# Local attention scores from stacked high and low fp32r parts, with a two-block key ring, instead of native float32 products

**Trace summary.** One profiled execution on the slowest core, in us unless ns is written; L12 is line 12 of the kernel. 1 busy time (PEld: TensorE's weight loads), 2 busy tenths in 40 slices (PEclk: granted clock), 3 DMA queues, 4 the chain that ended last, 5 costly groups with the idle time before them and its releaser, 6 DMA issues. The chain is left out here.

```text
span 3512.8 us, 58258 instructions
## 1 busy us (share of the span) xinstructions
PE 3331.2 (95%) x21917; PEld 2829.4 (81%) x21917; DVE 2148.5 (61%) x4025; ACT 1613.3 (46%) x2481; POOL 622.3 (18%) x801
## 2 busy tenths in 40 slices
PE   7999999999999999999999499999999999999992
PEld 5777777677788778788777399999999999999991
DVE  3555555454698888665555765656555565565556
ACT  3656666453444444454444244444444444444443
POOL 1111101341122222043333101000011111111102
PEclk9999999999999999999999699999999999999996
DMA  7444444457655555666665555555555555555577
GB/s 236 166 134 155 146 139 161 162 192 193 185 173 163 164 159 157 203 226 198 205 206 179 205 188 169 168 167 169 172 164 172 173 173 173 168 166 173 173 251 282
DMA packets 540755, 633.07 MB, mean 180 GB/s; under 512 B 82432, under 2 KB 421984, under 8 KB 540576
## 3 DMA queue, kind: packets, MB, share of 16 engines
q1 hardware_dynamic: 492768, 484.99, 43.4%
q0 software_dynamic: 40944, 135.07, 12.2%
q10 hardware_dynamic: 6864, 10.60, 0.8%
HBM read 504.72 MB, written 125.86 MB: 180 GB/s over the span
## 5 line engine op out<-in xcount | busy, mean ns | idle before, releaser
L2991 DVE TENSOR_TENSOR moe_w_lo<-c_w_raw,moe_w_hi 128x2048 fp32r<-128x2048 f32 x192 | 439.9, 2291 | 366.9 <-ACT moe_w_hi L2905 364.5
L111 PE MATMUL moe_pg<-c_parts,moe_w_hi 128*128 128x320 f32 x2048 | 634.5, 310 | 0.4 <-DVE c_parts L3030 0.4
L113 PE MATMUL moe_pg<-c_parts,moe_w_lo 128*128 128x320 f32 x2048 | 632.8, 309 | 0.0
L112 PE MATMUL moe_pg<-c_parts,moe_w_hi 128*128 128x320 f32 x2048 | 632.7, 309 | 0.0
L2905 ACT CAST moe_w_hi<-c_w_raw 128x2048 fp32r<-128x2048 f32 x192 | 364.5, 1899 | 86.8 <-PE moe_pd L3166 73.0
L111 PEld LDWEIGHTS moe_pg<-c_parts,moe_w_hi 128*128 128x128 f32 x2048 | 384.5, 188 | 2.0 <-DVE c_parts L3030 0.9
L112 PEld LDWEIGHTS moe_pg<-c_parts,moe_w_hi 128*128 128x128 f32 x2048 | 384.5, 188 | 0.6
L113 PEld LDWEIGHTS moe_pg<-c_parts,moe_w_lo 128*128 128x128 f32 x2048 | 384.5, 188 | 0.0
L111 PE MATMUL gla_pd<-c_parts,gla_w_hi 128*128 128x512 f32 x640 | 260.5, 407 | 10.0 <-DVE c_parts L1265 4.6
L113 PE MATMUL gla_pd<-c_parts,gla_w_lo 128*128 128x512 f32 x640 | 253.1, 395 | 0.0
L112 PE MATMUL gla_pd<-c_parts,gla_w_hi 128*128 128x512 f32 x640 | 252.2, 394 | 0.0
(11 more groups left out here) (420 smaller groups left out, 7339.2 us busy)
## 6 DMA issues: line engine op xcount, KB each, us to landing
c_w_raw<-in_w_gate_e_dram SPq DMA_DIRECT2D x64, 1024.0 KB, 4.7
c_w_raw<-in_w_up_e_dram SPq DMA_DIRECT2D x64, 1024.0 KB, 4.8
c_w_raw<-in_w_down_e_dram SPq DMA_DIRECT2D x64, 1024.0 KB, 4.9
c_w_raw<-in_w_in_dram SPq DMA_DIRECT2D x80, 512.0 KB, 4.0
c_w_raw<-in_w_in_dram SPq DMA_DIRECT2D x35, 1024.0 KB
mix_sg<-scratch_gate SPq DMA_DIRECT2D x40, 512.0 KB, 5.6
scratch_gate<-gla_sg POOLq DMA_DIRECT2D x79, 256.0 KB, 2.9
c_h_raw<-scratch_hT SPq DMA_DIRECT2D x33, 512.0 KB, 7.0
```

Of the source, the lines that this page charges most:

```text
L111: pe.matmul(out, w_hi, x_hi, start=start, stop=False)
L112: pe.matmul(out, w_hi, x_lo, start=False, stop=False)
L113: return pe.matmul(out, w_lo, x_hi, start=False, stop=stop)
L2991: dve.tensor_tensor(w_lo[:, m % 2], w_raw[:, m % 2], w_hi[:, m % 2].bitcast(F32), ALU.subtract).then_inc(s_wlo, 1)
```

**Old kernel.**

| what | value |
|---|---|
| median of 3 runs | 3511.55 us (3510.31 to 3513.6) |
| profiled execution | 3514.61 us, span 3512.8 us |
| mean granted TensorE clock | 0.976 |
| TensorE (PE) busy over the span | 3331.2 us, 95% |
| weight loads (PEld) | 2829.4 us, 81% |
| VectorE (DVE) busy | 2148.5 us, 61% |
| ScalarE (ACT) busy | 1613.3 us, 46% |
| GpSimd (POOL) busy | 622.3 us, 18% |

**Computes.**

```
def windowed_gqa(q, k, v, sink):          # L = 128, G = 4
    qb = q.reshape(B, nb, L, N_KV_HEADS, G, HEAD_DIM)
    kw, vw = band(k), band(v)             # blocks before, own, after
    s = jnp.einsum('bnqhgd,bnkhd->bnhgqk', qb, kw).astype(jnp.float32) * (HEAD_DIM ** -0.5)
    s = s - slopes[:, :, None, None] * jnp.abs(dist).astype(jnp.float32)
    s = jnp.where(valid[None, :, None, None], s, -jnp.inf)
    m = jnp.maximum(s.max(-1), sk)        # sk: the sink of each head
    p = jnp.exp(s - m[..., None])
    denom = p.sum(-1) + jnp.exp(sk - m)
    o = jnp.einsum('bnhgqk,bnkhd->bnqhgd', (p / denom[..., None]).astype(v.dtype), vw)
```

**Patch.** Each head's scores now use all 128 rows of TensorE. For a key head, one half of the partitions of `q` holds the rounded (fp32r) query and the other half its low part; `k_hi` holds the rounded key in both halves and `k_lo` its low part in both. Two products, q with `k_hi` and q with `k_lo`, sum to the full score. ScalarE writes the high parts from the PSUM bank (q in two half-partition copies, k in four), and VectorE then subtracts to make the low parts (two operations for q, four for k). A bank of k or q is now free when VectorE is done with it. Keys and values live in a ring of two blocks, so a window that wraps in the ring takes its keys in two runs. q has one buffer instead of two, and GpSimd copies the last tile of each block to `q_last`. The score rows `sc` are double-buffered by step, with the sink column copied in at every step. The plan has 16 instead of 12 steps from block 1, and 6 instead of 10 MID steps in the last block.

```diff
--- before.py
+++ after.py
@@ -423,13 +423,13 @@
     dense = [j for j, (kind, _i, _c) in enumerate(BLOCK_UNITS) if kind not in ("la", "vt")]
     mid, end = {}, {}
     x = 0
-    for b, n in enumerate((16, 12, 16, 16)):
+    for b, n in enumerate((16, 16, 16, 16)):
         slots = [(b, j) for j in dense[6:18]] + [(b + 1, j) for j in dense[1:5]]
         for slot in slots[:n]:
             end[slot] = x
             x += 1
     for i, j in enumerate(dense[6:]):
-        if i < 10:
+        if i < 6:
             mid[NB - 1, j] = x
             x += 1
         end[NB - 1, j] = x
@@ -461,13 +461,13 @@
         wa_raw = soft[:, 3].rearrange("p (d n) -> p d n", d=2)
         ba = M.sb("ba", [P, 2, 2])
 
-        q = M.sb("q", [P, 2, G, BLK])
-        kT = M.sb("kT", [P, T])
-        v = M.sb("v", [P, NT, P])
+        q, q_last = M.sb("q", [P, KV, G, BLK], F32R), M.sb("q_last", [P, KV, G, P], F32R)
+        k_hi, k_lo = M.sb("k_hi", [P, KV, 2 * BLK], F32R), M.sb("k_lo", [P, KV, 2 * BLK], F32R)
+        v = M.sb("v", [P, 2 * TPB, P])
         bias = M.sb("bias", [P, NH, W], BF16)
         sink = M.sb("sink", [P, NH])
         nsink = M.sb("nsink", [P, G, KV])
-        sc = M.sb("sc", [P, NH, W + 1])
+        sc = M.sb("sc", [P, KV, 2, W + 1])
         pr = M.sb("pr", [P, 2, KV, W + 2])
         dist = pr[:, 0, 0, 0:W]
         pT = M.sb("pT", [P, KV, 3, G, P])
@@ -491,6 +491,7 @@
         s_w = K.pa_w
         s_whi, s_wlo = M.sem("w_hi"), M.sem("w_lo")
         s_unit, s_evac = M.sem("unit_done"), M.sem("unit_read")
+        s_qk, s_ql = M.sem("q_or_k_low"), M.sem("q_last_kept")
         s_abs, s_min, s_exp, s_ln, s_lat = M.sem("gate_abs"), M.sem("gate_min"), M.sem("gate_exp"), M.sem("gate_ln"), M.sem("log_gate")
         s_sx, s_silu = M.sem("sigmoid"), M.sem("silu")
         s_st = K.pa_stored = [K.sem(f"stored{i}") for i in range(8)]
@@ -525,6 +526,29 @@
         def evac_no(b, j):
 
             return b * N_ACT + sum(kind in ACT_KINDS for kind, _i, _c in BLOCK_UNITS[:j]) + 1
+
+        def qk_no(b, j):
+
+            return b * 5 + sum(kind in ("k", "q") for kind, _i, _c in BLOCK_UNITS[:j]) + 1
+
+        def heads(n):
+
+            return slice(n * HD, (n + 1) * HD), slice((1 - n) * HD, (2 - n) * HD)
+
+        def k_cols(b):
+
+            return slice((b + 1) % 2 * BLK, ((b + 1) % 2 + 1) * BLK)
+
+        def key_runs(first, end):
+
+            runs = []
+            for t in range(first, end):
+                at = (t + TPB) % (2 * TPB)
+                if runs and runs[-1][1] == at * P:
+                    runs[-1][1] += P
+                else:
+                    runs.append([at * P, (at + 1) * P])
+            return runs
 
         def width(m):
 
@@ -621,8 +645,7 @@
                     act.wait_ge(s_nm, x + 1)
                     wait(act, s_t, x - 1)
                     for n in range(KV):
-                        h = n * G + g
-                        ins = act.activation(pr[:, x % 2, n, at:W + 1], sc[:, h, at:W + 1], ACT.Exp,
+                        ins = act.activation(pr[:, x % 2, n, at:W + 1], sc[:, n, x % 2, at:W + 1], ACT.Exp,
                                              bias=nm[:, t % 2, g, n:n + 1], accum_out=rs[:, t % 2, g, n:n + 1])
                     ins.then_inc(s_p, 1)
 
@@ -644,16 +667,28 @@
                     bank = pu[n % BANKS]
                     act.wait_ge(s_unit, n + 1)
                     if kind == "k":
-                        act.copy(kT[:, b * BLK:(b + 1) * BLK], bank[:]).then_inc(s_evac, 1)
+                        if b >= 2:
+                            act.wait_ge(s_sc, ((b - 1) * TPB + 1) * G)
+                        for n in range(KV):
+                            for rows in heads(n):
+                                ins = act.copy(k_hi[rows, n, k_cols(b)], bank[heads(n)[0], :])
+                        ins.then_inc(s_evac, 1)
                     elif kind == "v":
                         wait(act, s_lat, b)
                         act.copy(vT, bank[:]).then_inc(s_evac, 1)
                     elif kind == "vt":
-                        act.copy(v[:, b * TPB:(b + 1) * TPB].rearrange("p t n -> p (t n)"), bank[:]).then_inc(s_evac, 1)
+                        if b >= 2:
+                            act.wait_ge(s_pv, (b - 1) * TPB + 1)
+                        at = b % 2 * TPB
+                        act.copy(v[:, at:at + TPB].rearrange("p t n -> p (t n)"), bank[:]).then_inc(s_evac, 1)
                     elif kind == "q":
-                        if b >= 2:
-                            act.wait_ge(s_sc, ((b - 1) * TPB) * G)
-                        act.activation(q[:, b % 2, i], bank[:], ACT.Copy, scale=HD ** -0.5).then_inc(s_evac, 1)
+                        if b and i == 0:
+                            act.wait_ge(s_sc, (b * TPB - 1) * G)
+                            act.wait_ge(s_ql, b)
+                        for n in range(KV):
+                            own = heads(n)[0]
+                            ins = act.activation(q[own, n, i], bank[own, :], ACT.Copy, scale=HD ** -0.5)
+                        ins.then_inc(s_evac, 1)
                     elif kind == "l":
                         act.copy(rank[0], bank[2 * RANK:4 * RANK, :]).then_inc(s_g, 1)
                         act.wait_ge(s_gs, b + 1)
@@ -780,17 +815,17 @@
                     ins.then_inc(s_bias, 1)
                     dve.wait_ge(s_c, 144)
                     dve.tensor_scalar(nsink[:].rearrange("p g n -> p n g"), sink[:].rearrange("p (n g) -> p n g", n=KV), -1.0,
-                                      None, ALU.mult)
-                    dve.tensor_copy(sc[:, :, W:W + 1], sink[:].unsqueeze(2)).then_inc(s_bias, 1)
+                                      None, ALU.mult).then_inc(s_bias, 1)
                     dve.wait_ge(s_bias, 2)
 
                 def scores(x):
                     t, g, lo, hi, at = pair(x)
                     dve.wait_ge(s_sc, x + 1)
-                    wait(dve, s_p, x - 3)
+                    wait(dve, s_p, x - 1)
+                    dve.tensor_copy(sc[:, :, x % 2, W:W + 1], sink[:].rearrange("p (n g) -> p n g", n=KV)[:, :, g:g + 1])
                     for n in range(KV):
                         h = n * G + g
-                        ins = dve.tensor_tensor_reduce(sc[:, h, at:W], p_s[n][:, 0:(hi - lo) * P],
+                        ins = dve.tensor_tensor_reduce(sc[:, n, x % 2, at:W], p_s[n][:, 0:(hi - lo) * P],
                                                        bias[:, h, lo * P:hi * P], 1.0, FAR, ALU.add, ALU.max,
                                                        mx[:, t % 2, g, n:n + 1])
                     ins.then_inc(s_s, 1)
@@ -814,6 +849,22 @@
                         ins = dve.tensor_scalar(pr[:, x % 2, n, at:W], pr[:, x % 2, n, at:W], rden[:, t % 2, g, n:n + 1],
                                                 None, ALU.mult)
                     ins.then_inc(s_n, 1)
+
+                def low_unit(b, j):
+
+                    kind, i, _c = BLOCK_UNITS[j]
+                    bank = pu[UNIT_NO["unit", b, j] % BANKS]
+                    dve.wait_ge(s_evac, evac_no(b, j))
+                    for n in range(KV):
+                        own, other = heads(n)
+                        if kind == "k":
+                            for rows in (own, other):
+                                ins = dve.tensor_tensor(k_lo[rows, n, k_cols(b)], bank[own, :],
+                                                        k_hi[own, n, k_cols(b)].bitcast(F32), ALU.subtract)
+                        else:
+                            ins = dve.scalar_tensor_tensor(out=q[other, n, i], in0=bank[own, :], scalar=HD ** -0.5,
+                                                           in1=q[own, n, i].bitcast(F32), op0=ALU.mult, op1=ALU.subtract)
+                    ins.then_inc(s_qk, 1)
 
                 def step(x, m):
                     if x == 0:
@@ -857,6 +908,8 @@
                             step(MID[b, j], None)
                         if j == NU - 1 and b < NB - 1:
                             split_h(b + 1, range(6))
+                        if kind in ("k", "q"):
+                            low_unit(b, j)
                         if kind == "l":
                             dve.wait_ge(s_g, b + 1)
                             dve.tensor_tensor(rank[1], pu[n % BANKS][0:2 * RANK, :], rank[0], ALU.add).then_inc(s_gs, 1)
@@ -953,6 +1006,10 @@
                     for j, (kind, i, _c) in enumerate(BLOCK_UNITS):
                         if (b, j) in MID:
                             step(MID[b, j])
+                        if kind == "l":
+                            pool.wait_ge(s_qk, qk_no(b, j) - 1)
+                            wait(pool, s_sc, b * TPB * G)
+                            pool.tensor_copy(q_last[:], q[:, :, :, (TPB - 1) * P:TPB * P]).then_inc(s_ql, 1)
                         if kind == "gq":
                             pool.wait_ge(s_evac, evac_no(b, j))
```

(22 more changed lines are left out.)

**Predicted.** The prediction took TensorE to bound the projection stage, so only its time and new waits count. From 3511.5 us it took 11.3 for scores and added 9 for bank stalls: 3509 us, range 3501 to 3517.

**Outcome.** The edit hardly moved the run time (+0.32%).

The kernel became slower: 3521.97 us (median of 8 runs, 3518.98 to 3528.14) against 3511.49 us, a ratio of 1.0032 with a 95% interval of 1.0024 to 1.0041. The profiled execution took 3520.98 us (span 3518.9 us).

The account below looks back on a forecast made before the run.

Parts of the forecast that it names:

- TensorE sets the pace of the projection stage, and VectorE has room: Projection stage, 200 to 300 us: TensorE busy for all 100 us, VectorE 55%, ScalarE 62%; only TensorE time and waits count.
- Gain of the score products: Attention steps: four fp32r products take 0.68 us against 0.85; 9.5 us over some 56 steps, 1.8 in 16 edge steps.
- The q bank: After the last q unit: bank held near 2.8 us against 0.60, stalling TensorE 2 us in four of five blocks, 8 us.
- The k bank: After the k unit: four copies and four subtractions, some 5.5 us, just fit under the v unit; 1 us allowed.
- The strongest way to be slower: Through the q units VectorE falls behind, each q bank stalling TensorE 1 to 2 us: about 3525 us; slower had chance 0.09.

**Why the prediction was wrong.**

The main cause: TensorE, which sets the pace of this stage, got about 21.5 us of new waits by the traces, and they use up the whole gain of the scores. Two kinds make up most of them. For 11.4 us TensorE waits for the low parts of q and k, whose making holds the banks: with low parts made without reading the banks (they are then zero) the changed kernel took 3513.4 us in place of 3522.0. And 7.0 us are for adaLN weights in the last block, from which the new plan takes four attention steps: the native-score kernel with the new plan alone took 3517.5 us against 3511.4, and the changed kernel with half of those bytes, which leaves out half of the modulation sums, 3512.6 against 3522.0. With both taken away it took 3502.1, faster than the kernel before. The forecast had allowed 9 us for the first kind and nothing for the second; taking the moved steps as free is the step that failed.

1. **TensorE sets the pace of the projection stage, and VectorE has room: right except in block 0.** TensorE was busy 98.3 of the 100 us from 200 to 300 after the change, and the added VectorE time there (55 to 64 us) brought little standstill by itself: with the same operations reading ScalarE's copies in place of the banks, the waits for low parts went, and 2.3 us of waits until VectorE had read the score buffers stayed. In block 0, where VectorE also prepares tables and weights, it had no room: in the same run TensorE waited 4.5 us there for x rows that VectorE came to late, against 1.2 before.

2. **Gain of the score products, 11.3 us forecast: the mechanism was right, the products' own gain a little smaller, the whole gain larger.** A full step's scores took 0.709 us by the distance from their start to the first transpose, in place of 0.847; four products of 384 columns thus start 0.177 us apart, where 0.17 was forecast. The edge steps' scores went from 0.634 to 0.472. Over all steps that is 9.8 us; the eight steps whose keys wrap in the ring took 0.87 to 0.92 us in place of 0.85. Not forecast was the time around the native products: a median of 0.318 us from the product ahead to the scores before, 0.234 after, and 0.630 to 0.572 us for the six transposes behind them when a unit follows. With these a full step saves 1.795 - 1.515 = 0.28 us and an edge step 1.363 - 1.061 = 0.30; 56 and 16 of them, and a little in the wrapping ones, make about 21 us. This sum is read from the traces, for most steps from others of the same form; no run measured the gain alone.

The Trainium skill (FP8 and Floating Point Precision, TensorE Precision Notes) says that true fp32 takes four passes through the array. Estimated from that page, at one column a cycle of 2.4 GHz, two heads of 384 columns one behind the other would take 1.28 us. The trace shows 0.847, and the measurement decides. The two heads lie on different halves of the rows, and an overlap in part would explain the difference, but no run tests that.

3. **The q bank, a stall of 2 us in four blocks, 8 us: right in mechanism and place, and in the total partly by luck.** TensorE waited 6.2 us ahead of the rank unit (the low-rank gate behind the last q unit) in four blocks (1.93, 1.47, 1.29 and 1.51), less than forecast, and 1.9 ahead of a q unit in block 0, which was not forecast. A half-partition copy took 591 ns where a full one took 597, and a half-partition subtraction 689, so two of each make the chain twice as long as a full-width one, and the bank is held for 2.7 us in place of 0.6.

4. **The k bank, 1 us allowed: too small.** The wait came where it was not looked for: 3.3 us ahead of the transposes of v in block 0. ScalarE had begun to write `k_hi` at 58.6 us, but VectorE, which first made bias tables and the low parts of two sets of weights and waited 1.5 us for ScalarE, began `k_lo` only at 67.3.

5. **The moved steps were not in the sum at all: the step that failed.** The forecast took the new plan, with 16 steps from block 1 and 6 instead of 10 MID steps (steps in the middle of a unit) in the last block, as a shift that costs nothing. With native scores and that plan alone the kernel took 6.1 us more, and its waits for adaLN weights went from 2.8 to 6.9 us. In the last block sixteen of the units are each followed by a modulation product whose 1 MB of weights GpSimd can only ask for when the product before it is done. From that moment the load took 6 to 7.5 us to land when GpSimd asked at once, more when other work of its queue came first. Units with a second step leave about 8.5 to 12 us for this, units without 5 to 9.5 (waits not counted). The worst place in the changed kernel, on GpSimd and TensorE (two timelines of the same stretch):

```profile
768.13 0.74 POOL L1022 DMA_DIRECT2D scratch_gv<-pa_st  x1 [2.96 <-ACT pa_st L705]
774.88 0.80 POOL L959 DMA_DIRECT2D scratch_oa<-pa_oT  x1 [6.01 <-ACT pa_oT L662]
775.67 1.55 POOL L993 DMA_DIRECT2D pa_x<-in_w_ada_dram  x2
```

```profile
770.78 1.07 PE L1135 MATMUL pa_pu<-pa_x,c_cS 128*2 128x64 f32 x64
...
781.63 0.63 PE L1135 MATMUL pa_pu<-pa_x,c_cS 128*2 128x64 f32 x32 [3.20 <-DMA pa_x<-in_w_ada_dram]
```

The buffers were free at 771.8 us. GpSimd stood until 774.88 at the store of an attention output that ScalarE had not copied yet, and asked for the weights only at 775.67; TensorE came 3.2 us too early. In the kernel before, one load was asked for even later, 4.5 us after its buffers were free, but two steps and a product with v lay above it and TensorE did not wait. Of the 9.8 us, 3.9 fall at this place and 2.9 two units earlier, at another unit that lost its MID step. The other 3.05 us fall at a q unit, whose steps the plan does not move and where the kernel before waited 2.3 us.

Moving the six MID steps to the end of the block did not help: it raised these waits from 9.8 to 16.0 us and the time to 3526.9 us. So it is not enough to say that the end of the block is short of steps: 7.7 of the 16.0 us fell at three late units that then had two steps, where GpSimd asked 3.4 to 6.3 us after the buffers were free. Both count, how late GpSimd asks and how much work lies above the load.

6. **The clock was not in the sum.** Behind waits of about 3 us TensorE ran at 1.2 GHz for a stretch (granted clock 0.50 from 70 to 73 and from 664 to 670 us). The windows of the changed kernel over its first 50 us of projection and its last block (the clock follows the five busy times):

```profile
50.00:100.00 50.00, 40.46 (x179) 31.38 (x179) 26.97 (x41) 22.37 (x39) 12.37 (x11) 0.97 0.42 122
...
620.00:805.00 185.00, 171.38 (x1844) 136.66 (x1844) 93.93 (x242) 88.87 (x179) 72.33 (x118) 0.97 0.52 174
```

In the kernel before the same windows are:

```profile
50.00:100.00 50.00, 46.56 (x216) 35.94 (x214) 26.95 (x43) 22.51 (x37) 11.70 (x10) 1.00 0.51 153
...
620.00:805.00 185.00, 180.36 (x1882) 127.97 (x1882) 90.04 (x240) 88.19 (x190) 70.65 (x118) 0.99 0.53 174
```

The loss against it is 50 x 0.03 + 185 x 0.02, about 5 us. With half of the adaLN bytes the granted clock from 620 to 805 us was 0.99 again and the waits fell by 5.5 us, while the median time fell by 9.4 us. That fits, but that the clock makes the difference was not shown.

7. **The strongest way to be slower, VectorE behind at every q bank for 3525 us: near in time, wrong in cause.** TensorE waited for a q bank five times, not at every unit, and about a third of the new waits (7.0 of 21.5 us) were for the loads of the last block.

What stays open: the waits and the clock do not sum exactly to the timed difference. By the traces they make about 21.5 us of new waits and 5 us of clock against 21 us of gain, some 5 to 6 us, while the stage grew by 7 us. Another 2.4 us came between the first GLA gate product and the first expert product. The profiled executions of all kernels took 1196.1 to 1202.7 us there (1197.6 before, 1200.0 after), so this may be chance.

**What to carry to other kernels.**

When a change rearranges a hand-made interleaving, go through every transfer that was hidden under the moved work, and compare its time from the release of its buffer to its landing, with what stands ahead of it in the queue that asks for it, with the work that is left above it. When an accumulator bank gets a second reader, price the whole chain until the bank is free at the tightest reuse of the ring, since half-partition operations cost as much as full ones here (591 against 597 ns for a copy). A gain of a few microseconds on the leading engine is easily lost to waits of two or three, some of which cost clock as well.

**What the runs showed of the hardware that was not expected.**

The products next to native float32 products over 64 rows took longer than those next to fp32r products over 128 rows: the fp32r product ahead is followed after 0.318 us instead of 0.234, and the six transposes behind take 0.630 us instead of 0.572. The number format and the half rows changed together, so no run says which of them does it. Halving the bytes of two transfers shortened the time from buffer release to landing far less than by half: from 6.2 to 7.4 us down to 4.3 to 6.2, where GpSimd asked 0.3 us after the release in both.
